# A hybrid decoder layer on eight cores: the sums of the two key blocks' probabilities given to GpSimd, with loads and orders around them moved

## What was changed

It does the following. (1) From mixing tile 1 on, `PTs = PT[:, 0:512] + PT[:, 512:1024]` is made by GpSimd; for tile 0 VectorE still makes it. VectorE's `meta_sums` now come just ahead of the next `pv` in the list instead of right after the masks. (2) GpSimd's casts of the MLP weights start later, stand between its sums, and `up0` becomes the last of them; its reloads of MLP weights wait for the last tile's residual rows. (3) The two meta score products write 64 rows each, side by side, instead of accumulating over all 128. (4) The first two `up` products of the MLP are made ahead of the last tile's `ot`. (5) Squares, variances and rows of the MLP norm of tile 0 move into mixing tile 1. (6) At the start x comes first and `g1` and `identf` come by ScalarE's queue; the orders of the first projections, of the `fo`/`fa` folds, of two loads and of the PSUM banks outside attention change.

```diff
@@ -24,6 +24,7 @@
 POOL_LAG = 5
+EARLY_UP = 2
 KB = 1024
@@ -48,7 +49,7 @@
     out += [("k", 0, 0), ("k", 0, 1), ("v", 0, 0), ("v", 0, 1)] + [("tr", -1, 1)] + [("tr", 1, b) for b in range(TB)]
-    out += [("k", 1, 0), ("k", 1, 1), ("v", 1, 0), ("v", 1, 1), ("kh", 0), ("kh", 1), ("vh", 0), ("zp", 0, 0), ("zp", 0, 1), ("zh", 0)]
+    out += [("zp", 0, 0), ("zp", 0, 1), ("zh", 0), ("k", 1, 0), ("k", 1, 1), ("v", 1, 0), ("v", 1, 1), ("kh", 0), ("kh", 1), ("vh", 0)]
     out += [("q", t, c) for t in range(2) for c in range(4)] + [("zp", 0, 4), ("zp", 0, 5), ("zh", 2)]
@@ -95,15 +96,13 @@
             out.append(("me", t, s // 2))
-        out += fill[i:i + first[s]]
+        fold = folds[3 * s - 6:3 * s - 3] if s > 1 else []
+        out += fold[0:1] + fill[i:i + first[s]] + fold[1:2]
         i += first[s]
             out += [("pv", t, s - 1), ("de", t, s - 1)]
-        out += fill[i:i + second[s]]
+        out += fill[i:i + second[s]] + fold[2:3]
         i += second[s]
-        if s > 1:
-            out += folds[0:3]
-            folds = folds[3:]
     out += [("pv", t, 7), ("de", t, 7)]
@@ -117,7 +116,7 @@
         lists.append(one)
-    lists[-1] += [("ot", nt - 1, b, hf) for b in range(TB) for hf in range(2)]
+    lists[-1] += [("up", 0, c) for c in range(EARLY_UP)] + [("ot", nt - 1, b, hf) for b in range(TB) for hf in range(2)]
     return lists
@@ -132,7 +131,7 @@
     bank_of, before, last = {}, {}, {}
-    rr = 0
+    rr = -sum(len(keys) for keys in order[:nt - 1]) % 8
 
@@ -157,15 +156,15 @@
             else:
-                if key[0] == "ya" and key[2] == 0:
+                if key[-1] == 0 and (key[0] == "yp" or key[0] == "ya" and key[1]):
                     rr = 0
                 inside = False
-    rr = 0
+    rr = EARLY_UP
     for t in range(nt):
-        for c in range(32):
+        for c in range(EARLY_UP if t == 0 else 0, 32):
             group(("up", t, c), [rr % 8])
@@ -436,11 +435,7 @@
 
-            sp.dma_start(out=identf[:], in_=ident_d).then_inc(sems["ident"], 16)
-            x_rows(0, 0)
-            sp.dma_start(out=g1[:], in_=gmix_d.partition_broadcast(128)[:, 0, :]).then_inc(sems["g1"], 16)
-            for b in range(1, TB):
-                x_rows(0, b)
+            norm_rows(0)
             for b in range(2):
@@ -498,8 +493,8 @@
                 x_rows(0, b)
+            load_pooled(1)
             sp.dma_start(out=g2[:], in_=gmlp_d.partition_broadcast(128)[:, 0, :]).then_inc(sems["g2"], 16)
-            load_pooled(1)
             load_ga(1)
@@ -519,11 +514,10 @@
                     load_gp(t + 1)
-                if t == 1:
-                    for b in range(TB):
+                for b in range(TB):
+                    if t == 1:
                         sp.wait_ge(sems["u2_row"], b + 1)
                         sp.dma_start(out=u2_s[b], in_=ub2[:, b % 2, :]).then_inc(u2_out[b % 2], 16)
-                for b in range(TB):
                     sp.wait_ge(h2_out[b], 16 * t)
@@ -652,6 +646,13 @@
                              lambda kc: wot[:, kc, hf * 512:(hf + 1) * 512])
+                elif stage == "up":
+                    if t == 0 and c % 8 == 0:
+                        pe.wait_ge(mlp_in[f"up{c // 8}"], 32 if c == 16 else 16)
+                    if c == 0:
+                        for b in range(TB):
+                            pe.wait_ge(turned2[b], 16 * (t + 1))
+                    mm = run(key, 8, lambda kc: wup[:, c // 8, kc, (c % 8) * 128:(c % 8 + 1) * 128], lambda kc: u2T[:, kc, :])
                 mm.then_inc(sems["mm"], 1)
@@ -679,8 +680,9 @@
                 for p in range(2):
-                    mm = pe.matmul(bank(key), lhsT=KTm[:, p, :], rhs=qT[t % 2][:, 4 * p:4 * p + 4, b * 128:(b + 1) * 128],
-                                   start=(p == 0), stop=(p == 1))
+                    mm = pe.matmul(bank(key)[64 * p:64 * p + 64, :], lhsT=KTm[:, p, 64 * p:64 * p + 64],
+                                   rhs=qT[t % 2][:, 4 * p:4 * p + 4, b * 128:(b + 1) * 128],
+                                   start=True, stop=True, tile_position=(0, 64 * p))
                 mm.then_inc(sems["mm"], 1)
@@ -728,16 +730,8 @@
             for t in range(nt):
-                for c in range(32):
-                    key = ("up", t, c)
-                    if t == 0 and c % 8 == 0:
-                        pe.wait_ge(mlp_in[f"up{c // 8}"], 32 if c == 16 else 16)
-                    if c == 0:
-                        for b in range(TB):
-                            pe.wait_ge(turned2[b], 16 * (t + 1))
-                    free(key)
-                    mm = run(key, 8, lambda kc: wup[:, c // 8, kc, (c % 8) * 128:(c % 8 + 1) * 128], lambda kc: u2T[:, kc, :])
-                    mm.then_inc(sems["mm"], 1)
+                for c in range(EARLY_UP if t == 0 else 0, 32):
+                    dense(("up", t, c))
                 for pos, b, hf in down_order(t, nt):
@@ -833,6 +827,8 @@
 
+            act.dma_start(out=g1[:], in_=gmix_d.partition_broadcast(128)[:, 0, :]).then_inc(sems["g1"], 16)
+            act.dma_start(out=identf[:], in_=ident_d).then_inc(sems["ident"], 16)
             for b in range(TB):
@@ -885,8 +881,11 @@
                             act.activation(out=dst, in_=tstg[:, j, :], func=AF.Exp).then_inc(sems["tables"], 1)
-                    if stage_ == "ya" and t == 1 and key[2] % 2 == 1:
-                        squares2(0, key[2] // 2)
+                    if stage_ == "ot" and key[1] == 0 and key[3] == 1 and key[2] < 2:
+                        squares2(0, key[2])
+                    if key == ("de", 1, 7):
+                        squares2(0, 2)
+                        squares2(0, 3)
             for t in range(nt):
@@ -940,6 +939,17 @@
                                          op0=ALU.mult, op1=ALU.mult).then_inc(sems["u2_row"], 1)
+
+            def block_sums(n):
+
+                if n >= 2:
+                    tp, s2 = divmod(n - 2, 8)
+                    dve.wait_ge(*ev("mm", "de", tp, s2))
+                dve.wait_ge(sems["masked"], 2 * n + 2)
+                for r in range(2):
+                    pt = PT[:, tabs_of(n) + r, :]
+                    dve.tensor_tensor(out=PTs[:, tabs_of(n) + r, :], in0=pt[:, 0:512], in1=pt[:, 512:1024],
+                                      op=ALU.add).then_inc(sems["presum"], 1)
 
@@ -1041,7 +1051,7 @@
                 rows(-1, b)
-            late, step = [], 0
+            late, step, unsummed = [], 0, []
             for i, keys in enumerate(order):
@@ -1050,8 +1060,14 @@
                             rows(3, b)
+                    if stage_ == "pv" or stage_ == "qk" and key[2] == 1:
+                        for n in unsummed:
+                            if n < 8:
+                                block_sums(n)
+                            meta_sums(n)
+                        unsummed = []
                     step += 1
-                    if late and (step - late[0][1] >= POOL_LAG or len(late) > 2):
+                    if late and (step - late[0][1] >= (POOL_LAG if -mixing < t < 0 else 2 * POOL_LAG) or len(late) > 2):
                         pool_out(late.pop(0)[0])
@@ -1074,23 +1090,13 @@
                                 dve.tensor_tensor(out=pt, in0=pt, in1=tab[:, kvh, :], op=ALU.mult).then_inc(sems["masked"], 1)
-                        for r in range(2):
-                            pt = PT[:, tabs_of(n) + r, :]
-                            dve.wait_ge(sems["masked"], 2 * n + r + 1)
-                            if r == 0 and n >= 2:
-                                tp, s2 = divmod(n - 2, 8)
-                                dve.wait_ge(*ev("mm", "de", tp, s2))
-                            dve.tensor_tensor(out=PTs[:, tabs_of(n) + r, :], in0=pt[:, 0:512], in1=pt[:, 512:1024],
-                                              op=ALU.add).then_inc(sems["presum"], 1)
-                        if s % 2:
-                            meta_sums(n)
+                        unsummed = [n]
                     elif stage_ == "me":
                                           op=ALU.mult).then_inc(sems["mmasked"], 1)
-                        meta_sums(8 * t + 2 * key[2])
                     elif stage_ == "de":
@@ -1130,10 +1136,10 @@
                                               scalar2=1.0 / (2 << (j // 2)), op0=ALU.mult, op1=ALU.mult).then_inc(sems["pws"], 1)
-                    if key == ("ya", 1, 7):
+                    if key == ("ya", 1, 0):
                         variances2(0)
-                    if stage_ == "qk" and t == 2 and key[2] < TB:
-                        rows2(0, key[2])
+                    if stage_ == "ya" and t == 1 and key[2] in (2, 3, 5, 7):
+                        rows2(0, (2, 3, 5, 7).index(key[2]))
             dve.wait_ge(sems["gfin"], 16)
@@ -1158,6 +1164,16 @@
                                    op=ALU.pow).then_inc(sems["rsq"], 1)
+
+            def block_sums(n):
+
+                tp, s2 = divmod(n - 2, 8)
+                pool.wait_ge(*ev("mm", "de", tp, s2))
```

(33 more changed lines are left out.)

## The program it belongs to

```python
def hybrid_layer(h, ...):
    u = rms_norm(h, norm_mix_g)
    z = u @ w_in
    z_pool, z_q, z_k, z_v, z_gp, z_ga = jnp.split(z, [o1, o2, o3, o4, o5], axis=-1)
    pooled = multiscale_pool(z_pool)
    mixed = jnp.einsum("blgc,gcd->blgd", pooled, pool_w).reshape(B, L, POOL_WIDTH)
    y_pool = (mixed * pool_scale) @ w_pool_br
    y_attn = sliding_window_attention(q, k, v, sinks, rel_bias) @ w_attn_br
    merged = jax.nn.sigmoid(z_gp) * y_pool + jax.nn.sigmoid(z_ga) * y_attn
    h = h + merged @ w_out
    u2 = rms_norm(h, norm_mlp_g)
    h = h + jnp.square(jax.nn.relu(u2 @ w_up)) @ w_down
    return h
# in sliding_window_attention, per block of 128 queries:
#   s = q k^T * scale + bias over [meta, block before, own block]
#   probs = exp(s - m) / (sum(exp(s - m)) + exp(sink - m)); o = probs @ v
```

## Where the time went without the edit

| | us |
|---|---|
| median of 3 runs | 2050.61 |
| the runs | 2212.3, 1992.22, 2050.61 |
| profiled execution, its own time | 1989.76 |
| its span (slowest core; cores from 1975.3) | 1988.2 |
| PE busy | 1870.1 (94%) |
| DVE, ACT, POOL busy | 650.9, 660.2, 533.7 |

### Profiler output for the unedited kernel

How to read it: one execution, slowest core, us unless ns; L and a number is a source line. 1 busy time by engine, 2 the same in 40 slices (tenths; PEclk the granted TensorE clock), 3 DMA queues, 4 the chain that set the end, 5 groups by cost and what they waited for, 6 DMA issues and landing times.

```text
span 1988.2 us, 27109 instructions; the slowest of 8 cores (1975.3 to 1988.2 us)
## 1 busy us (share of the span) xinstructions
PE 1870.1 (94%) x8864; PEld 832.2 (42%) x9040; DVE 650.9 (33%) x1066; ACT 660.2 (33%) x1043; POOL 533.7 (27%) x615
## 2 busy tenths in 40 slices
PE   4999999999798978999999999999999999999998
PEld 2444444444333323333334444444444444444443
DVE  2122211220455776778874012121211011121202
ACT  4243443344452443444541303122131404132220
POOL 3344334433320000000000514334250605233240
PEclk9999999999999999999999999999999999999999
DMA  9935324343459677775377422222212122322201
GB/s 211 172 117 160 103 110 127 117 149 121 103 112 254 139 186 170 201 182 162 126 178 240 152 64 85 64 85 64 82 41 48 64 64 85 64 85 64 85 1 43
DMA packets 115927, 232.53 MB, mean 117 GB/s; under 512 B 64528, under 2 KB 76944, under 8 KB 108944
## 3 DMA queue, kind: packets, MB, share of 16 engines
q1 hardware_dynamic: 100896, 187.79, 29.2%
q0 software_dynamic: 14896, 42.99, 13.5%
HBM read 180.43 MB, written 78.64 MB: 130 GB/s over the span
## 4 chain that ended last, share of the span: by engine, by line
PE 82%; DMA 7%; issue 4%; DVE 4%; ACT 1%; POOL 1%; SPq 0%; DVEq 0%; another core or an unknown queue 0%; POOLq 0%; ACTq 0%
PE ps L580 57%; PE ps L750 22%; DMA xs<-x_own 3%; DMA gp<-s_gp 1%; DMA pooled<-s_pooled 1%; PE ps L699 1%; PE ps L671 1%; DMA s_u<-ub 1%; DVE PTs L1083 1%; DMA s_h<-xs 1%; PE ps L682 1%; DVE PTs L953 1%; DVE gp L1011 1%; PE ps L712 1%; PE ps L695 1%
## 5 line engine op out<-in xcount | busy, mean ns | idle before, releaser
L580 PE MATMUL ps<-u2T,wup 128*128 128x512 bf16 x2008 | 443.2, 380 | 6.4 <-DVE xs L1028 4.3
L750 PE MATMUL ps<-wdn,arena 128*128 128x512 bf16 x2006 | 441.0, 379 | 2.2
L1280 POOL TENSOR_TENSOR arena<-relu 128x512 bf16<-128x512 f32 x256 | 281.4, 1102 | 153.9 <-ACT relu L795 153.4
L580 PEld LDWEIGHTS ps<-u2T,wup 128*128 128x128 bf16 x2048 | 200.7, 98 | 247.7 <-issue 7.6
L750 PEld LDWEIGHTS ps<-wdn,arena 128*128 128x128 bf16 x2048 | 200.4, 98 | 241.6
L795 ACT ACTIVATE relu<-ps 128x512 f32<-128x512 f32 x256 | 152.7, 596 | 289.6 <-PE ps L580 286.9
L849 ACT ACTIVATE PT<-ps 128x1024 bf16<-128x1024 f32 x128 | 123.8, 1019 | 178.1 <-PE ps L671 178.1
L795 ACT ACTIVATE stage<-ps 128x512 bf16<-128x512 f32 x192 | 114.5, 597 | 191.8 <-PE ps L580 189.3
L906 ACT ACTIVATE junk<-xs 128x1024 bf16<-128x1024 f32 x32 | 33.8, 1057 | 416.6 <-DVE xs L1148 416.6
L1148 DVE TENSOR_TENSOR xs<-xs,ps 128x512 f32<-128x512 f32 x64 | 43.7, 686 | 386.7 <-PE ps L750 386.4
L580 PE MATMUL ps<-pooled,wpb 128*128 128x512 bf16 x494 | 122.8, 391 | 28.6 <-DVE gp L1011 20.1
(11 more groups left out here) (104 smaller groups left out, 1567.6 us busy)
## 6 DMA issues: line engine op xcount, KB each, us to landing
xs<-x_own SPq DMA_DIRECT2D x64, 512.0 KB, 9.3
xs<-s_h SPq DMA_DIRECT2D x60, 512.0 KB, 5.4
s_h<-xs SPq DMA_DIRECT2D x32, 512.0 KB, 4.6
out<-xs SPq DMA_DIRECT2D x32, 512.0 KB, 2.8
s_q<-stage SPq DMA_DIRECT2D x16, 512.0 KB, 2.6
s_pooled<-pooled_st SPq DMA_DIRECT2D x8, 1024.0 KB, 5.0
s_ga<-stage SPq DMA_DIRECT2D x16, 512.0 KB, 3.1
s_gp<-stage SPq DMA_DIRECT2D x16, 512.0 KB, 2.8
```

What stands on the lines that cost most here:

```text
L580: mm = pe.matmul(o, lhsT=lhs(kc), rhs=rhs(kc), start=(kc == 0), stop=(kc == nk - 1))
L750: mm = pe.matmul(bank(("dn", t, b, hf)), lhsT=arena[:, j * 8 + kc, b * 128:(b + 1) * 128], rhs=wdn[:, j, kc, hf * 512:(hf + 1) * 512], sta ...
L1280: pool.tensor_tensor(out=arena[:, c, :], in0=relu[:, n % 2, :], in1=relu[:, n % 2, :], op=ALU.mult).then_inc(sems["relued"], 1)
```

## A guess before measuring

TensorE was taken as the bound outside steady mixing tiles, where VectorE's ring through GpSimd would set the step. From 1989.8 us, 24 lost in the ring and 26 won elsewhere gave 1988 us, range 1955 to 2045.

## On the chip

New time over old: 1.0075, so slower.

| | us | ratio to before, 95% interval |
|---|---|---|
| before, 4 runs | 1992.12 to 2212.3, median 2021.41 | |
| after, 4 runs | 2005.57 to 2009.41, median 2006.7 | 1.0075 [1.0051, 1.0099] |

The ratio leaves out runs in which the cores of one die ran at a lower granted clock (of before it uses those at 1992 us), which is why it is above 1 although the median of before is higher. The change made the kernel slower by 0.75%, some 15 us. The profiled execution of after took 2006.16 us.

A forecast was written before the change was run, and what follows sets the result against it.

The forecast's parts named there:

- The start: Before tile 0's `ya`: new order and banks return about 6 of 11.8 us of keys' emptying, the start 2.
- the way into the MLP: At the end of mixing: early `up` products and residual loads give about 4 us.
- The ring: VectorE's round per mixing step, waiting on GpSimd's sums ahead of `ao`: 6.4 us against 5.9, costing about 24 us.
- The place of the sums: Mixing tiles: sums win back at most three or four idle us in each of seven; later place given no gain.
- All other edits: Outside the steady mixing tiles: fewer waits at start, in tiles 1 and 2 and at the end, 26 us won.
- The waits between 680 and 810 us: Tiles 1 and 2, gated pool products: 10 of 17.1 us back, 4 more from a clock dipping less than 0.94.
- The strongest way to the other side: Mixing: GpSimd and VectorE slow each other, step 7 us, kernel 2025; slower still if late casts hold up MLP weights.

## Afterwards

### Why the prediction was wrong

The kernel went from 1992 us to a median of 2006.7 us, ratio 1.0075 [1.0051, 1.0099]. The forecast was 1988 us, practically no change: a cost of 24 us in the mixing tiles against 26 us won elsewhere. Two terms failed. The cost in the tiles was 38.5 us instead of 24, and the largest of the gains, 14 us from waits and clock between 680 and 810 us, hardly came. The start and the way into the MLP gave more than forecast, 22.0 us instead of 12. With either of the two failed terms as forecast, the kernel would by this sum still have become some 2 to 5 us slower; it took both to make it 15.

**The main cause of the loss** is that VectorE, which runs in order, now waits for GpSimd's sums of step s before it makes `ao` (the attention output) of step s - 1, and `ao` frees the PSUM bank of TensorE's next `pv` (the product with the values). TensorE's waits for `ao` rose from 6.9 to 42.6 us. With the same sums on GpSimd, as long as before, and `ao` put ahead of the meta sums, the kernel took 1978.7 us, 28 us less, and those waits were 2.6 us. With the sums on VectorE at the new place it took 1965.8 us, so GpSimd at that place costs 41 us in all. In the seven mixing tiles in which GpSimd sums, the order accounts for 36.5 of 41.6 us; the 5.1 that remain go with longer waits for the meta sums (16.4 us against 11.1).

**The ring, forecast: right in kind, too small.** The prediction named this ring: masks, GpSimd's sums, meta sums, `ao`, one emptying. It put it at 6.4 us a step against 5.9 now, 0.5 us more in seven steps of seven tiles, 24 us. Measured, a mixing tile without a long stall grew from 60.8 us (mean of four) to 66.3 (mean of four: 65.9, 67.1, 66.6, 65.6), 5.5 us a tile and 38.5 over seven. All of it lies between the first and the eighth `pv` of a tile, 37.2 to 37.6 us before and 42.1 to 43.6 after. So the seven steps were counted rightly, and 0.8 us was added to each, from 5.3 or 5.4 to between 6.0 and 6.2. The ring's length was put 0.2 to 0.4 too high, and what was mis-sized most is the step of before: 5.9 is the tile less its 13.9 us of `ya` (the products with the attention branch's weights), over eight. That spreads 9.6 us over the steps which lie outside them, ahead of the first `pv` and behind the last, and which the change left as they were.

Two sums on GpSimd took 2.3 us (1154 ns each at the median), not 2.2. The Trainium skill ("GPSIMD Engine Reference", section 3.1) gives some 2.6 cycles an element for a two-input add; at the 1.2 GHz of its example that is, as an estimate, 1.11 us for 512 elements without the dispatch, and this trace agrees with 1.15.

**The place of the sums, forecast: no term of its own. Measured: 22 us of gain, hidden in the result.** The prediction let the sums win back at most three or four idle us in each of the seven tiles by leaving VectorE, and nothing by standing later in its order. With the sums on VectorE at their old place, right behind the masks, the kernel took 1988.1 us, at the new place, just ahead of the next `pv`, 1965.8: tile 0's `ya` starts 7.5 us earlier and a tile without a stall takes 59.1 to 59.4 us instead of 61.6 to 62.0. At the old place the sums stand ahead of the emptying of dense products, and TensorE's waits for those were 26.5 us; at the new place none of them shows. So the idea of moving the sums was good, and the choice of engine undid it.

**All other edits, forecast: 26 us. Measured: 4.** With the sums on VectorE at their old place and everything else as changed, the kernel took 1988.1 us against 1992. The gains at the start (5.7 us) and on the way into the MLP (8.0) are in it, but the seven tiles took 470.1 us instead of 454.8. Even a tile without a stall was longer, 61.7 us instead of 60.8, and which edit did that stays open.

**The waits between 680 and 810 us, forecast: 14 us back (10 of waits, 4 of clock). Measured: under 3.** The two tiles in question (74.3 and 68.0 us before, 84.7 and 65.9 after) exceeded two tiles without a stall by 20.7 us before and by 18.0 after. In TensorE's waits, 17.1 us became one of 15.6. The prediction counted on fewer casts in this stretch and on earlier rows, and didn't ask what the first cast would then meet: it starts at 669.4 us, the first MLP row is stored from 672.8 us, that store is over only at 693 us, and VectorE stands still for 15.61 us ahead of a row that reuses its buffer. The trace of before had shown this very wait, 8.28 us of the 17.1: a cast at 696.0 us, a row's store of 18.20 us beside it, VectorE waiting 8.0 us. The rows moved earlier and the casts later, and another cast met them. With that cast alone issued later the kernel took 1992.6 us, 14 us less, the tile 69.1 us instead of 84.7, and the two tiles exceeded two without a stall by 4.0 us. So the 14 us were there to be won, by keeping the cast away from the row stores. Another 6.4 of the 17.1 us had stood behind a late load of the gates; such a load now comes in tile 5. TensorE's granted clock was 0.83 between 680 and 740 us and 1.00 between 740 and 800, where it had been 0.94 in both. It was lowest (0.50 to 0.60) between 680 and 700 us, where TensorE stood idle until 695; what the clock alone cost wasn't separated.

**The start, forecast: 8 us (6 for the keys' emptying, 2 for the loads). Measured: 14.0 by the start of tile 0's `ya`.** TensorE's waits for the emptied keys fell from 11.8 to 2.4 us, and its first instruction came at 13.2 instead of 14.5 us; waits for the emptied `wpb` rose from 1.8 to 6.4 us and took a part back. With the sums at their old place only 5.7 of the 14.0 came. The rest, some 8 us, belongs to the sums' new place, which holds in tile 0 as well; so the 8 us forecast for the loads and orders alone were a little too many.

**The way into the MLP, forecast: 4 us. Measured: 8.0** (90.9 to 82.9 us from the last `ya` to the first `down` product). In TensorE's waits behind 1050 us, 4.8 us for `xs` and 1.5 us for `gp` are gone. The early `up` products and the residual rows loaded ahead of the weights weren't taken apart.

**The strongest way to the other side** was put at 2025 us, by GpSimd and VectorE slowing each other and by late casts holding up the MLP's weights. Neither happened: the way into the MLP became shorter, and the cast that harmed was the first, by a small store beside it. The masks took 686 ns in after, 689 before, and each of GpSimd's sums 1140 to 1207 ns. Where a VectorE product of two SBUF operands overlaps the start of GpSimd's pair by 0.2 us, the pair takes 2.31 us instead of 2.27. The Trainium skill ("SBUF — State Buffer", "SBUF: two separate sides") says that of a VectorE instruction with two SBUF inputs and a GpSimd instruction that reads SBUF, the one that starts first holds the shared ports for its whole length and the other blocks. This trace shows some 0.05 us of it, and can show little, because GpSimd's sums begin when the two masks of their step have ended.

What stays open: tile 5 (69.6 us in after, 65.6 with VectorE's sums at the new place, 67.6 at the old) holds a late load of the gates, with one wait of VectorE of 5.1 us. In before such a wait, 6.3 us, came in tile 3. On the slowest core it appeared in every kernel with the new times of the casts; on others it was missing (with VectorE's sums at the old place four of eight cores took 61.7 to 61.9 us for this tile). Moving that cast wasn't tried.

### What to carry to other kernels

Before work goes to an idle engine, write down the order of the engine that takes the result back, and ask what stands behind the wait there; put work that doesn't need the result, above all what frees a buffer of the bottleneck, ahead of it. A busy share doesn't tell what an engine's order costs: here the place of the sums on VectorE was worth 22 us, and taking them off VectorE cost time in either order tried, so try the place first. Take a step's present length from the steps themselves, not from the tile divided by their number. And a big transfer that is moved out of one stretch lands in another: look for the small store there that someone waits for, and look first whether the old trace already shows the two meeting.

### What the runs showed that was not expected

GpSimd's 1.15 us for a sum that VectorE makes in 0.42 us is 2.75 times as long, and at this size the engine that frees VectorE of 0.84 us a step takes 2.3 us and makes it wait up to 2.4 us. VectorE's waits for these sums between 810 and 1040 us, in after:

```profile
DVE PTs L963 <- POOL PTs L1175: 43.5, 24, 2.4
```

and with `ao` first, where they are shorter and TensorE waited for the meta sums only 10 times in the same stretch:

```profile
DVE PTs L963 <- POOL PTs L1176: 28.1, 27, 1.6
```

A small store of 256 KB took 20.2 us to land beside one cast from DRAM to DRAM in after, and 18.2 us beside another in before. With the cast issued some 21 us after the first store, the four stores landed in 3.2 us at the median.
